# Unit 4's x in another DMA queue, its squares later in the second step

## What was changed

The x of unit 4 (two blocks, 512 KB each) is started by GpSimd, behind the gate's weights and ahead of Wout, and counts on semaphores of its own. SyncE no longer starts it. In ScalarE's second step the squares of unit 4's x stand behind the sixth exponential instead of between the two gMLP gate activations. SyncE starts the bias of layer 1's gate only when the second half of Wout has landed; the bias of layer 0 is started as before.

```diff
-    d_xe = [[sem(f"d_xe{u}_{i}") for i in range(2)] for u in (2, 3)]
+    d_xe = [[sem(f"d_xe{u}_{i}") for i in range(2)] for u in (2, 3, 4)]
...
-    early = (2, 3)
+    early = (2, 3, 4)
...
             invert(prev, 1)
             gate_attn(a, 1, bA)
             gate_gmlp(a, 0, bD)
-            square(norms[0])
             gate_gmlp(a, 1, bB)
             prob(a, 0, 1, 0)
             v_square(a, 0, bA)
...
             v_scale(a, 0)
             prob(a, 0, 1, 1)
             prob(a, 0, 1, 2)
+            square(norms[0])
             scale(norms[0])
             k_scale(kvs[0], bC)
             q_square(b, 0, bA)
...
         nc.gpsimd.dma_start(out=spare[:], in_=gate0_d[:, 6:8].rearrange("p k n -> p (k n)")).then_inc(d_gate0[1], 16)
+        load_x(units[4])
         load_wout(0)
         nc.gpsimd.dma_start(out=WsT[:, 1], in_=wsT_d[1]).then_inc(d_wst[1], 16)
...
         for l in range(DEPTH):
+            if l:
+                sy.wait_ge(d_wo[1], 16)
             nc.sync.dma_start(out=gate_bc[:, l, :], in_=bada_gate_d[l].partition_broadcast(128)
                               ).then_inc(d_gbias[l], 16)
-        for i in range(2):
-            load_x(units[4], i)
         for g in range(NPAIR):
```

## What the kernel has to compute

```python
for l in range(DEPTH):                      # DEPTH 2, x is (2, 8192, 1024) float32
    ada = silu(c) @ w_ada[l] + b_ada[l]
    shift, scale, gate = jnp.split(ada, 3, axis=-1)
    h = _rms(x) * norm_gain[l]
    h = h * (1.0 + scale[:, None, :]) + shift[:, None, :]
    q, k, v, g_attn, u, v_gm, g_gm = jnp.split(h @ w_in[l], splits, axis=-1)
    attn = _windowed_gqa(q, k, v, q_gain[l], k_gain[l], sink[l])   # +-128 tokens, ALiBi, sink
    gm = _chunked_gmlp(u, v_gm, w_s[l], b_s[l])
    y = jnp.concatenate([attn * silu(g_attn), gm * silu(g_gm)], axis=-1)
    x = x + gate[:, None, :] * (y @ w_out[l])
```

## Where the time went without the edit

| what | value |
|---|---|
| time, median of 3 runs | 685.74 us |
| time of the profiled execution | 685.84 us |
| span of its slowest core | 684.8 us (all cores: 678.9 to 684.8) |
| TensorE busy | 615.9 us, 90% |
| VectorE, ScalarE, GpSimd busy | 64%, 59%, 19% |
| TensorE busy in the slice from 102.7 to 119.8 us | 3 tenths |
| granted clock of TensorE in that slice | 6 tenths of full speed, 9 or more in all others but the last |
| chain that ended last: TensorE, DMA | 76%, 10% |

### Profiler output for the unedited kernel

One profiled execution on the slowest core, in us unless ns is written; L12 is line 12 of the kernel. 1 busy time (PEld: TensorE's weight loads), 2 busy tenths in 40 slices (PEclk: granted clock), 3 DMA queues, 4 the chain that ended last, 5 costly groups with the idle time before them and its releaser, 6 DMA issues.

```text
span 684.8 us, 14616 instructions; the slowest of 8 cores (678.9 to 684.8 us)
## 1 busy us (share of the span) xinstructions
PE 615.9 (90%) x5045; PEld 431.9 (63%) x5045; DVE 438.6 (64%) x769; ACT 402.0 (59%) x762; POOL 128.6 (19%) x160
## 2 busy tenths in 40 slices
PE   0169883998999999999999999999999999999994
PEld 0157462565676767676767776767676767676751
DVE  0284251775757577777677876767676767676664
ACT  2126663455666657675667775757575757575650
POOL 6024010221213030202021323020202020202010
PEclk9999996999999999999999999999999999999997
DMA  8999995191918235302122967320202020100001
GB/s 140 207 201 169 205 184 120 47 182 50 210 38 189 59 97 120 124 32 93 63 94 55 209 139 135 114 93 32 93 32 93 32 94 32 63 32 32 32 32 61
DMA packets 16931, 68.99 MB, mean 101 GB/s; under 512 B 2004, under 2 KB 2132, under 8 KB 14940
## 3 DMA queue, kind: packets, MB, share of 16 engines
q0 software_dynamic: 6336, 30.94, 26.3%
q1 hardware_dynamic: 10524, 37.13, 15.4%
HBM read 79.07 MB, written 17.83 MB: 141 GB/s over the span
## 4 chain that ended last, share of the span: by engine, by line
PE 76%; DMA 10%; another core or an unknown queue 5%; DVE 3%; ACT 2%; issue 2%; SPq 1%; POOL 0%; ACTq 0%; DVEq 0%; POOLq 0%
PE ps L402 29%; PE ps L482 16%; DMA sb_xres<-xin 10%; PE ps L413 8%; PE ps L449 6%; PE ps L465 6%; PE ps L371 2%; PE ps L388 2%; PE ps L357 2%; PE ps L426 1%; PE ps L434 1%; PE ps L422 1%; PE ps L347 1%; PE ps L325 0%
## 5 line engine op out<-in xcount | busy, mean ns | idle before, releaser
L402 PE MATMUL ps<-sb_hT,sb_WA 128*128 128x256 bf16 x1920 | 221.6, 273 | 2.6 <-ACT sb_sg L735 2.0
L402 PEld LDWEIGHTS ps<-sb_hT,sb_WA 128*128 128x128 bf16 x1920 | 187.1, 98 | 27.5 <-issue 3.2
L792 ACT ACTIVATE sb_PT<-ps 128x512 bf16<-128x512 f32 x204 | 114.5, 586 | 14.6 <-PE ps L449 14.0
L1376 POOL COPY sb_Kz<-sb_Kn 64x1536 bf16<-64x1536 bf16 (+1 forms) x40 | 56.0, 1399 | 225.6 <-DVE sb_Kn L1016 223.0
L449 PE MATMUL ps<-sb_Qz,sb_Kz 128*128 128x256 bf16 x408 | 72.0, 275 | 16.7 <-ACT sb_PT L792 16.6
L1388 POOL TENSOR_TENSOR sb_rden<-sb_rden,sb_sg 128x512 f32<-128x512 f32 x34 | 39.3, 1155 | 241.1 <-ACT sb_rden L801 241.1
L482 PE MATMUL ps<-sb_Wout,sb_yTa 128*128 128x512 bf16 x272 | 72.5, 390 | 4.8 <-DVE sb_yTa L1092 4.6
L482 PE MATMUL ps<-sb_Wout,sb_yTm 128*128 128x512 bf16 x272 | 70.8, 383 | 0.0
L413 PE MATMUL ps<-sb_WA,sb_hT 128*128 128x512 bf16 x272 | 65.6, 385 | 0.0
L1041 DVE TENSOR_REDUCE sb_ssv<-sb_vsq 128x8 f32<-128x512 bf16 x34 | 23.3, 686 | 64.7 <-ACT sb_vsq L761 64.2
L1104 DVE TENSOR_TENSOR ps<-ps,sb_gate_bc 128x512 f32<-128x512 f32 x68 | 47.1, 693 | 27.1 <-PE ps L482 27.0
(11 more groups left out here) (113 smaller groups left out, 745.8 us busy)
## 6 DMA issues: line engine op xcount, KB each, us to landing
x<-sb_xres SPq DMA_DIRECT2D x18, 512.0 KB, 3.0
sb_xres<-x SPq DMA_DIRECT2D x17, 512.0 KB, 4.1
out<-sb_xres SPq DMA_DIRECT2D x16, 512.0 KB, 2.9
sb_xres<-xin SPq DMA_DIRECT2D x14, 512.0 KB, 5.5
sb_WB<-ada POOLq DMA_DIRECT2D x12, 512.0 KB, 9.4
sb_Wout<-w_out POOLq DMA_DIRECT2D x4, 1024.0 KB, 38.1
sb_Wout<-ada POOLq DMA_DIRECT2D x4, 512.0 KB, 25.2
sb_spare<-ada POOLq DMA_DIRECT2D x4, 512.0 KB, 14.8
```

The lines of the kernel that those rows point to most:

```text
L402: m = nc.tensor.matmul(pj[:, jj * 256:(jj + 1) * 256], lhsT=W[:, kc, c0:c0 + 128], rhs=H[:, kc, :], start=(kc == 0), stop=(kc == 7))
L792: nc.scalar.activation(out=PT[kv * 3 + r][:], in_=ps[3 + t % 2][:], func=AF.Exp).then_inc(s_pt, 1)
L1376: nc.gpsimd.tensor_copy(out=Kz[kv][half, :, c:c + n.w], in_=bass.AP(tensor=v.tensor, offset=v.offset, ap=[list(v.ap[0]), [0, 6], list(v.ap ...
```

## Timing with the edit

Run time went down by 1.2%.

| what | before | after |
|---|---|---|
| time, median | 685.61 us (4 runs; 685.47 us without one of 772.46) | 677.68 us (4 runs, 675.38 to 678.25) |
| ratio to the kernel before, 95% interval | | 0.988 (0.9851 to 0.991) |
| time of the profiled execution | 685.84 us | 675.38 us |
| spans of the 8 cores in it | 678.9 to 684.8, mean 682.5 | 667.2 to 674.3, mean 671.5 |

The change made the kernel faster by 1.2%, or 7.9 us. On the chip of the last two experiments the same pair gave 690.48 us (8 runs) and 679.25 us (5 runs): ratio 0.982 (0.9793 to 0.9848). In some executions, of either kernel, the cores of one die or both show a lower granted clock than usual and take some per cent longer; they are left out of every ratio and of all medians and means but the 685.61 us.

A forecast was written before the change was run, and what follows sets the result against it. TensorE, busy 90%, was held in the second step by ScalarE's squares waiting for unit 4's x. Removed wait 10.65 us and clock 2.7 us gave -13.3 us; +0.5 us normalisation, +0.3 us Wout: 673.2 us, range 669 to 681 us.

The forecast's parts named there:

- The sum: Second step: -13.3 us, from 10.65 us of removed TensorE wait and 2.7 us of regained clock.
- 2.7 us for the clock: TensorE from 117.06 to 122.77 us ran at nearly half pace; without the pause 2.7 us come back.
- the prediction's two ways: TensorE's wait goes because x lands earlier, ahead of Wout, and because the squares stand behind the exponentials.
- The side costs: +0.5 us for VectorE's delayed normalisation, k and q work; +0.3 us for TensorE wanting Wout's halves.
- the later normalisation: Squares (2.3 us) still run in ScalarE's free time and delay VectorE's normalisation, k and q work: +0.5 us.
- Forecast for Wout: Halves land at about 108 us in the mean, within 2 us; TensorE wants them at about 110 and 116 us: +0.3 us.
- the way to the other side: Wout's halves land 15 us late, at 121 and 130 us; the wait moves there and grows: about 687 us.
- the later steps: Steps after the second are set by TensorE and should only shift.
- The removed wait is worth 10.65 us: TensorE's standstill up to 117.06 us, before the second step's scores, counted as a gain of 10.65 us.

The follow-up runs named there:

- the last two experiments: Kernel after with four long-fulfilled semaphore waits more on GpSimd: 675.91 us, ratio 0.9797; beside it the kernel after unchanged: 679.25 us, 0.982.

## Afterwards

### Why the prediction was right in its sign and range, and too large in its size

It said 673.2 us, between 669 and 681 us, with a chance of 0.65 for less than 2% either way; measured were 677.68 us, 1.2% less than before. A gain of 12.4 us was forecast, 7.9 us came.

**The main cause, forecast rightly: TensorE no longer waits for unit 4's x.** In the kernel before, the squares of that x stood in ScalarE ahead of the exponential that frees TensorE's bank, and x landed at 113.37 us; TensorE stood still for 9.6 to 12.3 us, by core, and then ran its second gate half at nearly half pace. After the change there is no wait at this place. The sum had 10.65 us for the wait and 2.7 us for the clock, 13.35 us; between the two halves of the gate the time shrank by 13.0 us in the mean of the 8 cores (from 20.16 to 7.16 us), 10.9 us of it wait and 2.1 us clock. To the first output projection, as far as the 2.7 us were counted, 2.8 us came back on the slowest cores (2.93 us from the scores, where it was 5.71 us).

**Which part does it: the early x, without the squares.** The prediction said that moving the squares alone would free TensorE at 106.4 us. It did free the scores, but x still landed at 113.5 us, and with the squares moved alone a wait of 5.67 us stood before an output projection (3.9 us in the mean of the 8 cores): 678.2 us. With x early and the squares left at their old place no wait was left from 98 to 122 us: 674.95 us, a ratio of 0.9833 against 0.988 for the whole change. So the prediction's two ways don't stand side by side: where x is early, the order of the squares has nothing left to do. The early x was only run together with the later bias of layer 1, so what the bias does by itself isn't shown.

**The side costs were right.** Forecast were +0.5 us for the later normalisation; a wait of 0.60 us on VectorE appeared (0.81 us on two cores). Forecast for Wout was no change of its landing, 108 us in the mean, and nearly no wait. Its halves landed at about 108 us in the mean. SyncE had started the bias that waits for Wout's second half by 111.2 us, and TensorE wanted that half at 117.2 us; no wait on Wout is in the trace. So the way to the other side that the prediction named, Wout 15 us late, didn't happen. Nor did anything change in the later steps: from 176.8 us on before, and from 165.85 us on after, they took 505.70 and 505.63 us to the end.

**The step that was too large: "The removed wait is worth 10.65 us".** The wait did go, but it had been measured on the kernel before and was booked whole, as if TensorE would reach its place at the same time and as if nothing ahead of it counted. Two things were missing.

First, TensorE came later to the first half of the gate, by 1.96 us in the mean of the cores, and 1.55 us of that came with the change itself (the other 0.41 us were there before 85 us, within the scatter of the cores). The two DMA instructions that moved to GpSimd shift everything behind them in its instruction stream. One multiplication on GpSimd at 85 us, on which TensorE waits, then started 0.62 us instead of 0.27 us behind its input, on all 8 cores; TensorE's wait grew from 1.72 to 2.07 us; and behind the longer wait the granted clock fell, on core 0 to 0.58 between 88 and 92 us, which cost another 1.4 us. That was so on 7 of 8 cores, and on all 8 in a second profile, where no core of the kernel before had it. Four idle instructions more on GpSimd (waits that were long fulfilled) took the delay, the longer wait and the low clock away on all 8 cores, and 2.0 us off the mean span. That the position of the instructions makes the delay is shown; that it is a fetch of instructions is only argued. The Trainium skill's page "Runtime: NRT & Kernel Launch", section "Instruction fetch mechanics", says that an engine's instructions are refilled in blocks and that the cost of crossing a block's edge is mostly hidden. That would fit a delay which moves with the count of instructions; if it is this, 0.35 us of it were not hidden here. The traces don't settle it: they count packets of instruction queues, one or two between 84 and 90 us on each of the cores 0, 3 and 7, with the delay and without it, and none while the multiplication is late.

Second, the old wait had a fixed end, and so absorbed whatever went wrong ahead of it. With 3.5 us of matmuls added ahead of it, the kernel before took 686.8 instead of 685.8 us (one execution); on one core its wait shrank from 10.73 to 7.80 us, and on the four cores read the first half of the gate came 6.1 us later, the second only 0.6 us. The kernel after with the same addition took 3.7 us more in the mean span of its cores (676.16 against 672.45 us), though only 1.9 us more on the slowest one. So the 1.96 us, most of which the kernel before would have swallowed, count now.

**What is left over.** 13.0 us less 2.0 us is 11.0 us. By that much the mean span fell in the two profiled executions (from 682.5 to 671.5 us), and the time of the profiled execution by 10.5 us. But that was the shortest of the four of the kernel after. The mean span of all four was 672.45 us, 10.4 us below the 682.85 us of the kernel before (five executions, measured later), and the median time fell by only 7.9 us. The time is that of the slowest core, and it stood 4.8 us above the mean span in the four executions of the kernel after, 3.2 us in those five of the kernel before. When the same pair was run again, on another chip, it stood 4.3 us above it after and 4.9 us before, and the gain was 11.2 us. That a common landing time had held the cores together, and that the change lets them drift apart, would explain the first measurement and not the second. It stays open.

### What to carry to other kernels

A wait that ends with the landing of a transfer is worth its length only if nothing ahead of it moves: it absorbs every small loss before it, and when it goes, those losses count. Before booking it, look at what the change does to the instruction streams ahead, above all to an engine whose answer another one is waiting for. If a consumer waits for a transfer, move the transfer first and try the order of the consumer's work apart from it: here the order alone left a third of the wait in the mean of the cores, and half of it on one, and on top of the early transfer it brought nothing.

### What the runs showed of the hardware

- Two more DMA instructions on GpSimd made one multiplication, some 44 us after them, start 0.35 us later behind its input (0.62 against 0.27 us), on all 8 cores and in all four profiles of kernels that have them without further instructions; four more idle instructions made it 0.27 us again.
- TensorE's clock: behind a wait of 2.07 us at 86 us the granted clock fell, to 0.58 over 88 to 92 us on core 0 (in its second profile to 0.50 over 92 to 94 us, which is the lower of its two levels, 1.2 GHz); by the time TensorE then took, so it did on 15 of 16 cores in two profiles of the kernel after. Behind a wait of 1.72 us at the same place it stayed at 1.00, the level of 2.4 GHz, on core 0 of the kernel before and of the one with four idle instructions more, and TensorE's time was the full-speed one on all 16 cores. Neither wait decides it alone: with x early and the squares at their old place two cores of 8 kept their pace behind 2.07 us, and with the squares moved alone one core of 8 lost its clock behind 1.73 us.
- A block of x of 512 KB, issued in SyncE's queue at 78.8 us beside 1 MB of bias and what was left in GpSimd's queue, landed only 34.5 us later. Issued in GpSimd's queue at 40 us, ahead of Wout, x was there when ScalarE came for it at 101.2 us.
